# HGRN2 layer on 8 cores: modulation slabs and forget weights of k-tile 0 loaded ahead of the last three x tiles, its first half projected ahead of their turning

**Trace summary.** The page is one execution under the profiler, slowest core; times in us unless marked ns, Lnnn a source line. Parts: engine busy times, 40 slices in busy tenths (PEclk is TensorE's granted clock), DMA queues, the critical chain, the costliest instruction groups (busy, mean ns, idle before and its releaser), DMA issues.

```text
span 407.1 us, 6955 instructions; the slowest of 8 cores (404.0 to 407.1 us)
## 1 busy us (share of the span) xinstructions
PE 391.3 (96%) x2740; PEld 343.1 (84%) x2740; DVE 267.3 (66%) x539; ACT 159.5 (39%) x257; POOL 49.6 (12%) x106
## 2 busy tenths in 40 slices
PE   5789999999999999999999999999999999999994
PEld 2677888888888888898887888999899999999993
DVE  1579980988457688862448652283789777777775
ACT  5788971533223121131100131422575444444442
POOL 2334747001221111100001200000000000000000
PEclk9999999999999999999999999999999999999999
DMA  7999961900778744589001613999269999999901
GB/s 201 323 337 335 303 222 23 332 8 22 242 231 239 246 131 148 191 251 303 18 2 53 208 52 117 313 312 340 110 190 312 341 337 348 283 331 348 343 14 52
DMA packets 24514, 86.59 MB, mean 213 GB/s; under 512 B 2721, under 2 KB 2849, under 8 KB 24482
## 3 DMA queue, kind: packets, MB, share of 16 engines
q1 hardware_dynamic: 19874, 69.37, 52.7%
q0 software_dynamic: 4608, 16.78, 13.3%
HBM read 85.62 MB, written 0.52 MB: 212 GB/s over the span
## 4 chain that ended last, share of the span: by engine, by line
PE 45%; issue 42%; DMA 3%; DVE 1%; ACT 1%; DVEq 0%; POOLq 0%; POOL 0%
PE ps L1348 20%; PE ps L1385 17%; PE ps L1407 2%; PE ps L1436 2%; DMA raw<-w_q 2%; PE ps L1323 1%; DMA ada_raw<-ada 1%; PE ps L1465 1%; DVE ada_raw L906 1%; PE ps L1453 0%; DVE hT L950 0%; ACT h_f L624 0%; PE ps L1416 0%; ACT hT L630 0%; DVE x_tok L1316 0%
## 5 line engine op out<-in xcount | busy, mean ns | idle before, releaser
L1385 PE MATMUL ps<-w_split,hT 128*128 128x512 f32 x384 | 94.0, 396 | 0.0
L1348 PE MATMUL ps<-hT,w_split 128*128 128x512 f32 x384 | 89.7, 392 | 1.3 <-DVE hT L950 1.3
L1348 PEld LDWEIGHTS ps<-hT,w_split 128*128 128x128 f32 x384 | 71.4, 188 | 17.0 <-DVE hT L950 2.3
L1385 PEld LDWEIGHTS ps<-w_split,hT 128*128 128x128 f32 x384 | 70.3, 188 | 14.0
L1640 PEld LDWEIGHTS ps<-h,ffn_w 128*128 128x128 f32 x672 | 78.4, 190 | 1.5
L1640 PE MATMUL ps<-h,ffn_w 128*128 128x130 f32 x672 | 78.6, 275 | 0.0
L906 DVE SCALAR_TENSOR_TENSOR ada_raw<-ada_raw,cond 128x1024 f32<-128x1024 f32 x32 | 38.4, 1222 | 15.5 <-DMA ada_raw<-ada 15.4
L1650 PE MATMUL ps<-wd_split,act_split 128*128 128x512 f32 x132 | 35.1, 406 | 0.0
L564 POOL DMA_DIRECT2D ada_raw<-ada x32 | 17.2, 537 | 133.4 <-DVE ada_raw L906 133.4
L842 ACT ACTIVATE conv<-ps,vec 128x128 f32<-128x128 f32 x42 | 18.8, 457 | 33.0 <-PE ps L1640 33.0
L1436 PE MATMUL ps<-h_own,raw 128*128 128x130 f32 x256 | 30.6, 276 | 0.2 <-DMA raw<-w_q 0.2
(11 more groups left out here) (181 smaller groups left out, 466.0 us busy)
## 6 DMA issues: line engine op xcount, KB each, us to landing
ffn_w<-w_up SPq DMA_DIRECT2D x44, 512.0 KB, 16.7
ada_raw<-ada POOLq DMA_DIRECT2D x32, 512.0 KB, 5.4
ffn_w<-w_down SPq DMA_DIRECT2D x22, 512.0 KB, 17.8
ada_first<-ada SPq DMA_DIRECT2D x16, 512.0 KB, 9.9
x_sb<-x SPq DMA_DIRECT2D x8, 512.0 KB, 10.9
raw<-w_i SPq DMA_DIRECT2D x8, 512.0 KB, 8.2
raw<-w_q SPq DMA_DIRECT2D x8, 512.0 KB, 4.8
raw<-w_g SPq DMA_DIRECT2D x8, 512.0 KB, 6.9
```

Of the source, the lines that this page charges most:

```text
L1348: last = pe.matmul(ps[:, 2 * F_BANKS[h] + half, :], w_split[:, s, a, k * P:(k + 1) * P], hT[:, b, k, half * BANK:(half + 1) * BANK], start ...
L1385: last = pe.matmul(ps[:, bank, :], hT[:, a, k, tile * P:(tile + 1) * P], w_split[:, s, b, at_k:at_k + HALF * P], start=(k == 0 and m == 0) ...
```

**Timings so far.**

- time, median of 3 runs: 409.48 us (408.18 to 428.44)
- time of the profiled execution: 408.9 us
- its span, slowest core (all cores): 407.1 us (404.0 to 407.1)
- TensorE matmul busy: 391.3 us (96%)
- VectorE busy: 267.3 us (66%)
- ScalarE busy: 159.5 us (39%)
- chain that ended last: TensorE 45%, issue 42%, DMA 3%
- DMA: 86.59 MB, mean 213 GB/s

**Computes.**

```python
mod = (cond @ ada_w[i] + ada_b[i])[:, None, :]          # cond = silu(c)
sh1, sc1, g1, sh2, sc2, g2 = jnp.split(mod, N_MOD, axis=-1)
h = rmsnorm(x, pre_mix_g[i]) * (1.0 + sc1) + sh1        # x: 1024 tokens x 1024
proj = h @ w_in                                         # hgrn2_mixer
q, fz, i, g = jnp.split(proj, ...)
f = lb + (1.0 - lb) * jax.nn.sigmoid(fz)                # forget gates
...                                                     # recurrence, w_out, then the gated ConvFFN
x = x + g1 * rmsnorm(y, post_mix_g[i])
```

**Modification.** The load queue takes both slabs and the forget weights of k-tile 0 ahead of x tiles 5, 6 and 7. TensorE turns x tiles 0 to 4, projects unit 0 (the first half of k-tile 0, which needs x tiles 0 to 3), and then turns tiles 5 to 7. As unit 0 then holds PSUM banks 0, 2, 4 and 6, tiles 5 to 7 are turned into the odd banks: (1, 3), (5, 7), (1, 3). ScalarE and VectorE take their work in a fitting order, and 10 filler matmuls (7 before) follow tile 4 and again tile 7.

```diff
-        X_PAIR = [(2, 3, 0)[i % 3] for i in range(NT)]
+        X_EARLY = 5
+        X_PAIR = [(2, 3, 0)[i % 3] for i in range(X_EARLY)]
+        X_BANKS = {5: (1, 3), 6: (5, 7), 7: (1, 3)}
+        TURN_AFTER = {3: (0,), 4: (1,), 5: (2,), 6: (3, 4), 7: (5,)}
...
-        WARM, BETWEEN = 7, 2
+        WARM, BETWEEN = 10, 2
...
         def turned_x(i):
-            return pair(X_PAIR[i]).rearrange("p (k t) -> p k t", t=P)
+            if i < X_EARLY:
+                return ps[:, 2 * X_PAIR[i]:2 * X_PAIR[i] + 2, :].rearrange("p a (k t) -> p a k t", t=P)
+            return ps[:, X_BANKS[i][0]:X_BANKS[i][1] + 1:2, :].rearrange("p a (k t) -> p a k t", t=P)
+
+        def raw_x(i):
+            return x_raw[:, :, i * P:(i + 1) * P].rearrange("p (a k) t -> p a k t", a=2)
...
             for i in range(NT):
+                if i == X_EARLY:
+                    load_ada(0)
+                    load_ada(1)
+                    load_start(0)
                 load_x(i)
...
-            for k in range(3):
+            for k in range(1, 3):
                 load_ada(2 * k)
                 load_ada(2 * k + 1)
                 load_start(k)
...
             square_x(4)
-            square_x(5)
             move_x(3)
-            square_x(6)
-            square_x(7)
-            move_x(4)
-            move_x(5)
             first_split_hi(0)
             make_mods(0)
             round_unit(0)
+            square_x(5)
+            move_x(4)
+            square_x(6)
+            square_x(7)
+            move_x(5)
             move_x(6)
+            first_split_hi(1)
             move_x(7)
             round_unit(1)
-            first_split_hi(1)
             make_mods(1)
             scale_unit(2)
...
             normalise_x(4)
-            normalise_x(5)
-            normalise_x(6)
             ve.wait_ge(cond_made, 1)
             sum_mods(SCALE1, 0)
-            normalise_x(7)
             sum_mods(SHIFT1, 0)
             first_split_lo(0)
             begin_unit(0)
             split_unit(0)
+            normalise_x(5)
+            normalise_x(6)
+            normalise_x(7)
             sum_mods(SCALE1, 1)
...
             def turn_x(i):
 
-                if i >= 3:
-                    pe.wait_ge(*x_free(i - 3))
+                for j in TURN_AFTER.get(i, ()):
+                    pe.wait_ge(*x_free(j))
...
-            for i in range(NT):
+            for i in range(X_EARLY):
                 turn_x(i)
                 if i >= 3:
-                    keep_busy(2, BETWEEN if i < NT - 1 else WARM)
-            for u in range(len(UNITS)):
+                    keep_busy(2, BETWEEN if i < X_EARLY - 1 else WARM)
+            for h in range(START_HEADS):
+                start_tile(0, h)
+            turn_x(5)
+            keep_busy(X_BANKS[6][0], BETWEEN)
+            turn_x(6)
+            turn_x(7)
+            pe.wait_ge(*x_free(6))
+            keep_busy(X_BANKS[6][0], WARM)
+            for u in range(1, len(UNITS)):
                 for h in range(START_HEADS):
                     start_tile(u, h)
```

More of the change, by code:

```diff
@@ L444, in _, with load_start @@
             sp.dma_start(c_row, c).then_inc(c_in, 16)
+            def load_start(k):
+                sp.dma_start(raw[:, k // 2, k % 2 * BANK:(k % 2 + 1) * BANK], w_start[k]).then_inc(start_in[k], 16)
             for i in range(NT):
+                if i == X_EARLY:
+                    load_ada(0)
+                    load_ada(1)
+                    load_start(0)
                 load_x(i)
@@ L448, in _ @@
                     sp.dma_start(vec[:, :], vecs).then_inc(vec_in, 16)
-            def load_start(k):
-                sp.dma_start(raw[:, k // 2, k % 2 * BANK:(k % 2 + 1) * BANK], w_start[k]).then_inc(start_in[k], 16)
-            for k in range(3):
+            for k in range(1, 3):
                 load_ada(2 * k)
@@ L604, in move_x @@
                 sa.wait_ge(x_turned, i + 1)
-                sa.activation(x_raw[:, :, i * P:(i + 1) * P], turned_x(i), ACT.Copy).then_inc(x_moved_act, 1)
+                sa.activation(raw_x(i), turned_x(i), ACT.Copy).then_inc(x_moved_act, 1)
             def round_unit(u):
@@ L931, in move_x @@
                 ve.wait_ge(x_turned, i + 1)
-                ve.tensor_copy(x_raw[:, :, i * P:(i + 1) * P], turned_x(i)).then_inc(x_moved, 1)
+                ve.tensor_copy(raw_x(i), turned_x(i)).then_inc(x_moved, 1)
             def begin_unit(u):
@@ L1332, in turn_x @@
                 for k in range(KD):
-                    last = turn(pair(X_PAIR[i])[:, k * P:(k + 1) * P], x_sb[:, i, k * P:(k + 1) * P])
+                    last = turn(turned_x(i)[:, k // HALF, k % HALF, :], x_sb[:, i, k * P:(k + 1) * P])
                 last.then_inc(x_turned, 1)
@@ L1503, in start_tile @@
                 if u == 0:
-                    for i in (i for i in range(NT) if X_PAIR[i] == F_BANKS[h]):
+                    for i in (i for i in range(X_EARLY) if X_PAIR[i] == F_BANKS[h]):
                         pe.wait_ge(*x_free(i))
```

**Outcome.** About level: a run takes 0.36% more time than it did.

The changed kernel took 409.77 us (median of 6, 409.38 to 410.44), the kernel before on the same chip 408.3 us: ratio 1.0036, 95% interval 1.0022 to 1.005. It is 1.5 us slower, a small and measurable loss. Medians here are over all executions; ratios, intervals and the two times given for one run in the table leave out executions in which cores of one die ran at a lower granted clock and the time was longer, such as one of 428.44 us of the kernel before.

The account below looks back on a forecast made before the run. The start of k-tile 1's unbroken TensorE stretch was taken to decide: tile 7's move 2 us later, less 0.6 us, some 1.4 us lost, a little perhaps swallowed later; 410.4 us against 409.48 us, between 407.8 and 413.0 us.

Parts of the forecast that it names:

- a sum of 1.4 us: Start of k-tile 1: 2 us later through x tile 7's move, less 0.6 us back, so about 36.4 instead of 34.98 us.
- a later wait: Behind the start of k-tile 1: a wait that may swallow a little of the some 1.4 us lost.
- What decides: TensorE's unbroken stretch from k-tile 1 (34.98 us): the change is worth what its start moves; the rest follows.
- The price of the load order: Load queue: 1.57 MB at 338 GB/s brings slabs, weights and first projection 4.7 us sooner; x tile 7 lands at about 24.4 us.
- The early projection gives nothing: TensorE before k-tile 1: 3 us of early matmuls fill a gap, but the chain through x tile 7 is no shorter.
- what holds tile 7: TensorE: tile 7's turning waits behind the early projection and turnings, ends at about 30.2 us; moved at 31.2, before 29.16 us.
- The 0.6 us that come back: Between tile 7's move and k-tile 1's scaling: one weight rounding of 0.63 us is now done ahead of the move.
- The feared slower end: Start of the kernel: TensorE idles, falls to half rate, k-tile 1 delayed by 9 us: 418 us; slower by over 2%: 0.03.

**Why the prediction was right in its number and half wrong in its reason.**

The forecast was 410.4 us against 409.48 us, 0.9 us slower: a sum of 1.4 us, less 0.5 us that a later wait was to swallow. Measured were 409.77 us against 408.3 us, 1.5 us slower. The sum came out, and no later wait swallowed any of it. The 410.4 us was 0.6 us too high, as it was counted from 409.48 us and the kernel before took 408.3 us on the same chip.

**What decides.** The forecast said that the change is worth what the start of k-tile 1, the beginning of TensorE's unbroken work, moves. Right: over the 8 cores the ScalarE operation that starts k-tile 1 came 1.33 us later on average (29.93 to 31.26 us), the value stage, which follows it by 42 us, 1.27 us later, the kernel 1.47 us. On core 7, from which the forecast was worked out, the stretch began at 35.70 us, not at 36.4 us, against 34.98 us before; that core was the latest of the 8 in the trace before.

**The main cause of the loss is that x tiles 5 to 7 come later, because 1.3 MB of slabs and weights are loaded ahead of them.** With this load order alone, and each engine's order left as it was, ScalarE waited 4.33 us for tile 5 (core 0), squared tile 7 4.0 us later, started k-tile 1 3.9 us later, and the kernel took 412.59 us against 408.99 us (ratio 1.0089, 1.0064 to 1.0114). The change's new order on ScalarE and VectorE takes most of that back: weights and first half of k-tile 0 are rounded ahead of the square of tile 5, while tiles 6 and 7 are still on their way, and only the rounding of k-tile 1's weights stands between the moves of tiles 6 and 7. So tile 7, squared 4.6 us later, is moved 1.85 us later (3.9 us with the load order alone), and k-tile 1 starts 1.33 us later.

The page "DMA: Bandwidth & Descriptors" of the Trainium skill, under "Queues, rings and completion order", says that each DMA engine takes the descriptors of a queue's ring in their order. The trace agrees: one queue issued all these loads, and x tile 7 landed 16.0 us after its issue at 7.4 us with the slabs in front, 14.6 us after its issue at 5.0 us without, so at 23.4 us instead of 19.7 us (core 7 of both).

**The price of the load order: right within 1 us.** The forecast took 4.7 us from 1.57 MB at 338 GB/s for the weights, slabs and first projection; the first projection came 5.0 us earlier (26.98 to 21.96 us, mean core), and the square of tile 7 4.0 us later where only the load order was changed (19.40 to 23.43 us). The forecast had tile 7 land at 24.4 us; it landed at 23.4 us (core 7).

**The early projection gives nothing: right, and now measured.** With the 12 matmuls of the first half of k-tile 0 taken out of the kernel before, and the hole filled with filler matmuls so that the clock stayed up, the time fell by 0.6 us (ratio 0.9986, 0.9973 to 0.9999), and the second half of k-tile 0 started at 30.28 us instead of 30.46 us (mean core). In the changed kernel, projecting the first half behind the turning of tile 7 again, with the hole filled, left the start of k-tile 1 within 0.1 us of its place. Before k-tile 1 TensorE waits for hT, the rounded h and its rest, which ScalarE and VectorE make, so time freed on TensorE is worth next to nothing.

**The step that failed: what holds tile 7.** The forecast let the turning of tile 7 wait behind the early projection and three turnings on TensorE, and priced the delay from their durations (tile 7 moved 2 us later). The delay was nearly that, 1.85 us, but TensorE was not the only thing that held the tile. In the changed kernel TensorE was free 0.32 us before it could turn tile 7 and waited for VectorE to normalise it (core 7). With the early projection taken away from in front of the turnings and the clock kept up, the turning of tile 7 ended 4.59 us after the start of its square, as in the changed kernel, and the tile was moved within 0.1 us of the same time. What held it was the chain of ScalarE's square, GpSimd's root and VectorE's normalising, which the forecast left out. That chain starts late because the tile lands 3.56 us later and because ScalarE rounds the first half of k-tile 0 and serves tiles 4 to 6 first: the square starts 1.33 us behind the landing, 0.28 us before the change. TensorE's chain (early projection, turnings of tiles 5 and 6, then ScalarE's move of tile 6 and its rounding of weights) ends within 0.1 us of it. So moving tile 4 from PSUM to SBUF with VectorE, which brought the square of tile 7 0.8 us closer to the early projection, changed nothing either: then TensorE's chain held. That the forecast's one chain gave nearly the right sum, because the other is about as long, was luck. What shortening both would bring was not tried, nor was squaring tile 5 ahead of the rounding.

**The 0.6 us that come back: nearly right.** The forecast took 0.6 us back, because one rounding of weights is now done ahead of tile 7's move. Tile 7 is moved 1.85 us later and k-tile 1 scaled 1.33 us later; the difference, 0.5 us, is the rounding of the weights (0.62 us), now ahead of the last move.

**The feared slower end** (TensorE idle, then at half rate through the start, 418 us) did not come in the changed kernel: the early projection and its fillers keep the clock at 1.00. A milder form came where the first half of k-tile 0 was projected behind tile 7 again without fillers: an idle stretch of 3.11 us, then a granted clock of 0.62 over 4 us and a turning of 1.88 us instead of 1.03 us (core 0). There it cost 1.2 us (value stage at 74.37 us, 73.22 us with fillers), far from the 9 us of the forecast.

**What to carry to other kernels.**

In a load queue that is always full, as here (338 GB/s from 20 to 30 us), an early load is paid for by whatever it passes. Ask first which of the two the last operation before the steady stretch needs; here it needs the last x tile, and not the first weights. And look whether the engine that gets room was waiting for work or for data: TensorE waited for hT, so leaving out 3 us of its work brought about 0.6 us (0.04 to 1.1 us), and placing it earlier nothing that could be seen. When an experiment takes work out of TensorE, fill the hole, or the fall of the clock hides what was asked.

**What the runs showed of the hardware that was not expected.**

Less work made the kernel slower. The kernel before without the 12 matmuls of the first half of k-tile 0 took 411.07 us against 408.99 us: TensorE was idle for 4.15 us, the granted clock was 0.53 in the 4 us from 28 us on and 0.61 in the next (core 4), means between the two levels of 1.2 and 2.4 GHz, and only 12 matmuls fitted in that second stretch, 17 before. From 29 to 35 us it was 0.50, the lower level, throughout. With 16 more fillers in the hole the kernel took 408.08 us. The page "TensorE: Matmul & The Clock Gate" of the Trainium skill, under "What's actually happening", tells of a gate that knows half and full rate and follows how busy the engine was; the trace agrees, as 0.53 and 0.61 are means over stretches in which the level changed, and 0.50 stands also in the trace of the kernel with the load order alone (24 to 28 us, core 0, behind an idle stretch of 3.97 us). There the low clock cost nothing on the path: tile 7 was turned by 29.7 us, and ScalarE came to move tiles 6 and 7 at 30.13 us.
